# The second block's output product cut into three parts of K, with the mixers beside two of them

### Which function is being tuned?

```python
q, k, v, f, hy = split_projection(h @ w_in[l])
...
a = neighbourhood_attention(heads(q), heads(k), heads(v), kc_h, vc_h, na_rpb[l])
y = merge_groups(a, fourier_mix(f),
                 hyena_mix(hy, hy_conv_w[l], hy_conv_b[l], hyena_kernel_spectrum(L, *filt), hy_bias[l]),
                 mix_norm_g[l])
x = x + g1 * (y @ w_out[l])
...
x = x + g2 * conv_gated_mlp(modulate(rmsnorm(x, norm2_g[l]), sh2, sc2), *ffn)
```

### What does the change do?

The second part of the product is cut in two, `outb` for the Fourier tiles of K (8 to 11) and `outc` for the hyena tiles (12 to 15), 8 blocks of one chunk each, both in the three-pass form. The mixers run beside `outa` and all of `outb`, at 1.6 steps a chunk. PE no longer waits for the Fourier result and its norm's square root ahead of `outb`. `outc` is evacuated by one operation for each tile; ACT squares the two tiles of a block together behind the next block's chunk.

```diff
-RHY = 2.2
+RHY = 1.6
...
-        made(plan("outb", "w_out_2", 8, 8, cols(0, 2048, 256), "v", 2))
+        made(plan("outb", "w_out_2", 8, 4, cols(0, 2048, 256), "v"))
+        made(plan("outc", "w_out_2", 12, 4, cols(0, 2048, 256), "v"))
...
+        def last_part_v(e, g, q, t, what):
+            e.wait_ge(*mm.at("tile", g, q))
+            e.scalar_tensor_tensor(XT[:, t, :], tile_of(g, q), MOD[:, 32 + t, 0:1], XT[:, t, :], MUL,
+                                   ADD).then_inc(*ev_v.up((what, g), ("x", "out2", t)))
...
-            product_done(e, "outb")
+            product_done(e, "outc")
...
-            e.wait_ge(*fou.a.at("y", 3))
-            e.wait_ge(*mgd.a.at("rt", 8))
-            product = gemm_wide_p(e, PL["outb"], GX[:, 8:16, :], lambda e, k: e.wait_ge(*mgd.v.at("lo", 8 + 4 * (k // 4))))
-            side.beside(part(product, 2), RHY)
+            side.beside(gemm_p(e, PL["outb"], [(GH[:, 8:12, :], GL[:, 8:12, :])], lambda e, k: e.wait_ge(*mgd.v.at("lo", 8))), RHY)
             side.rest()
-            made(product)
+            made(gemm_p(e, PL["outc"], [(GH[:, 12:16, :], GL[:, 12:16, :])], lambda e, k: e.wait_ge(*mgd.v.at("lo", 12))))
...
-            product = stream(e, lo_to, 2, PL["outb"],
-                             lambda e, g, q, t, what: add_v(e, "out2", g, q, t, what, lambda t: MOD[:, 32 + t, 0:1]))
-            side.beside(part(product, 2), RHY)
+            side.beside(stream(e, lo_to, 2, PL["outb"], first_part_v), RHY)
...
-            made(product)
+            made(stream(e, lo_to, 2, PL["outc"], last_part_v))
...
-            product = stream(e, hi_to, 3, PL["outb"], None, lambda e, t: squares_a(e, "out2", t, ACA[:, :], SQA, "acc"))
-            side.beside(part(product, 2), RHY)
+            side.beside(stream(e, hi_to, 3, PL["outb"]), RHY)
...
-            made(product)
-            for t in range(13, 16):
+            def block_squares(e, block):
+                for t in (2 * block, 2 * block + 1):
+                    squares_a(e, "out2", t, ACA[:, :], SQA, "acc")
+
+            made(stream(e, hi_to, 3, PL["outc"], None, block_squares))
+            for t in range(14, 16):
```

### Where does the old version spend its time?

The page is one execution under the profiler, slowest core; times in us unless marked ns, Lnnn a source line. Parts: engine busy times, 40 slices in busy tenths (PEclk is TensorE's granted clock), DMA queues, the critical chain, the costliest instruction groups (busy, mean ns, idle before and its releaser), DMA issues.

```text
span 3073.2 us, 52303 instructions
## 1 busy us (share of the span) xinstructions
PE 2982.8 (97%) x21930; PEld 2640.9 (86%) x21930; DVE 2095.6 (68%) x2868; ACT 1414.6 (46%) x1977; POOL 237.0 (8%) x201
## 2 busy tenths in 40 slices
PE   8999999999999999999999999999999999999998
PEld 7898888887888888888888899889877888888887
DVE  6485774744755687888878985565677666666666
ACT  5342452533544573544535554444335445444443
POOL 1100321110100110000000310010010000000002
PEclk9999999999999999999999999999999999999999
DMA  7554566756744668888888877755345565665564
GB/s 249 170 166 134 162 204 198 231 184 196 240 151 147 214 182 280 276 277 276 276 277 272 280 231 232 225 149 171 115 127 158 183 191 175 200 189 182 179 188 133
DMA packets 527580, 619.94 MB, mean 202 GB/s; under 512 B 19450, under 2 KB 443541, under 8 KB 525984
## 3 DMA queue, kind: packets, MB, share of 16 engines
q1 hardware_dynamic: 518672, 586.31, 61.6%
q0 software_dynamic: 3344, 23.78, 2.2%
q10 hardware_dynamic: 5328, 6.49, 0.6%
HBM read 608.12 MB, written 8.39 MB: 201 GB/s over the span
## 4 chain that ended last, share of the span: by engine, by line
PE 81%; DVE 5%; ACT 2%; issue 1%; DMA 1%; POOL 0%; ACTq 0%; POOLq 0%; DVEq 0%
PE psum L601 37%; PE psum L602 19%; PE psum L570 4%; PE psum L572 4%; PE psum L573 4%; PE psum L635 2%; PE psum L637 2%; PE psum L638 2%; DVE wlo L527 1%; PE psum L1820 1%; PE psum L702 1%; PE psum L2051 0%; PE psum L2273 0%; PE psum L2532 0%; PE psum L2033 0%
## 5 line engine op out<-in xcount | busy, mean ns | idle before, releaser
L520 ACT ACTIVATE whi<-wraw 128x1024 fp32r<-128x1024 f32 (+1 forms) x948 | 978.1, 1034 | 996.3 <-PE psum L602 692.9
L527 DVE TENSOR_TENSOR wlo<-wraw,whi 128x1024 fp32r<-128x1024 f32 (+1 forms) x948 | 1154.4, 1233 | 252.9 <-ACT whi L520 252.6
L601 PE MATMUL psum<-g,whi 128*128 128x512 f32 x2816 | 997.5, 396 | 10.8 <-DVE g L2572 4.1
L601 PE MATMUL psum<-h,whi 128*128 128x512 f32 x2240 | 792.2, 395 | 2.5 <-DVE wlo L527 1.5
L602 PE MATMUL psum<-g,wlo 128*128 128x256 f32 x2816 | 787.8, 280 | 0.0
L601 PEld LDWEIGHTS psum<-g,whi 128*128 128x128 f32 x2816 | 529.9, 188 | 139.4 <-issue 8.4
L602 PE MATMUL psum<-h,wlo 128*128 128x256 f32 x2240 | 634.5, 283 | 0.0
L602 PEld LDWEIGHTS psum<-g,wlo 128*128 128x128 f32 x2816 | 530.0, 188 | 0.5
L601 PEld LDWEIGHTS psum<-h,whi 128*128 128x128 f32 x2240 | 422.1, 188 | 100.7 <-DVE wlo L527 2.2
L602 PEld LDWEIGHTS psum<-h,wlo 128*128 128x128 f32 x2240 | 422.5, 189 | 0.2
L570 PE MATMUL psum<-h,whi 128*128 128x256 f32 x1040 | 304.8, 293 | 24.6 <-DVE h L954 13.7
(11 more groups left out here) (484 smaller groups left out, 3218.8 us busy)
## 6 DMA issues: line engine op xcount, KB each, us to landing
wraw<-in_ffn_w SPq DMA_DIRECT2D x256, 512.0 KB, 5.0
wraw<-in_w_in SPq DMA_DIRECT2D x204, 512.0 KB, 3.7
wraw<-in_ada_w SPq DMA_DIRECT2D x192, 512.0 KB, 4.3
wraw<-in_ffn_w_up SPq DMA_DIRECT2D x160, 512.0 KB, 3.6
wraw<-in_w_out SPq DMA_DIRECT2D x64, 512.0 KB, 3.6
wraw<-in_ffn_w_down SPq DMA_DIRECT2D x64, 512.0 KB, 4.3
wraw<-in_xattn_wk SPq DMA_DIRECT2D x32, 512.0 KB, 4.4
wraw<-in_xattn_wv SPq DMA_DIRECT2D x32, 512.0 KB, 5.5
```

Of the source, the lines that this page charges most:

```text
L520: e.activation(high(i), raw(i), ACT.Copy).then_inc(*hi.up(i))
L527: e.tensor_tensor(low(i), raw(i), high(i).bitcast(F32), SUB).then_inc(*lo.up(i))
L601: e.matmul(both_of(g, j), w_hi[:, kk, s:s + 128], X[:, k, :], start=k == 0, stop=False, skip_group_check=True)
```

### How fast was the old version?

| | us |
|---|---|
| median of 3 runs | 3074.02 (3073.05 to 3077.04) |
| profiled execution, its own time | 3074.98 |
| its span, first to last instruction | 3073.2 |
| PE busy | 2982.8 (97%) |
| DVE busy | 2095.6 (68%) |
| ACT busy | 1414.6 (46%) |
| POOL busy | 237.0 (8%) |

### What did the forecast say?

PE bounds the kernel, busy 2982.8 of 3073.2 us. Terms 1.3 + 0.85 + 0 + 0.9 - 0.1 + 0 = +2.95 us gave a median of 3076.9, stated as 3077.0, range 3073.0 to 3082.0.

### Did it help?

Run time stayed within half a per cent, up by 0.16%.

The changed kernel takes 3079.42 us (median of 20 runs, 3073.04 to 3085.40), the kernel before 3074.82 in the same comparison (20 runs). The ratio is 1.0016, with an interval of 1.0009 to 1.0022: 4.9 us slower, between 2.8 and 6.8. In a later comparison the same kernel had 1.0012 (1.0003 to 1.0021). So it is slower, by less than 0.2%, as forecast in kind (3077.0, 3 us more than before). The two new terms are near their forecast size (0.7 and 0.6 for 0.85 and 0.9), and the clock adds about another 1.6 us where a rival had put it.

A forecast was written before the change was run, and what follows sets the result against it.

The forecast's parts named there:

- The two new terms: PE's wait at order 1's first DFT step, +0.85 us, and the longer wait ahead of `outc`, +0.9 us.
- The form: 16 chunks of `outb` and `outc` go from wide to three-pass form, 0.08 us each: +1.3 us.
- The first DFT step: Hyena's order 1: the step right behind the last transpose waits for ACT's copy, +0.85 us, bounds 0 and 1.9.
- The first inverse: Hyena's order 1: PE's wait of 3.2 us for DVE stays, 0 us, bounds -0.3 and +0.9.
- the prediction's own sign of being wrong: Wrong if the 3.2 or 4.5 us wait is gone, the clock is low elsewhere, or PE waits in `outc`.
- The first chunk of `outc`: PE's wait for the hyena features grows as DVE's cut comes a chunk later: +0.9 us, bounds 0 and +2.0.
- The clock behind it: Behind the wait ahead of `outc` the clock falls as before: -0.1 us, bounds -2.4 and 0.
- The end: `outc` and its last block: evacuation, splits, squares and sums all fit, 0 us, bounds -0.3 and +0.6.
- The rival that DVE falls behind in `outc`: POOL's sums hold back DVE's splits, PE waits for low parts: 5.8 us more, 3082.7; chance 0.10.
- The rival that the waits vanish: The wider spread covers the waits at the inverse and ahead of `outc`: 3066 us; chance 0.06.
- the second rival: The clock falls at order 1's inverse as well: 2.4 us more, 3079.4; chance 0.14.

The follow-up runs named there:

- e6: Changed kernel with DVE's scaling and cut of the hyena features both behind `outb` chunk 7; ratio to the kernel before 1.0015.
- e4: Changed kernel with DVE's scaling and cut of the hyena features in one side step behind `outb` chunk 6; ratio to the kernel before 1.0016.
- e3: Changed kernel with `outb` and `outc` in the wide form, evacuation in two operations and the earlier waits for the Fourier result; ratio to the kernel before 1.0034.
- the clean pair: Second profiles of the unchanged changed kernel and kernel before, neither losing clock at the first Fourier step; stage 151.36 against 147.24 us.
- e9: Changed kernel with 1.66 side steps a chunk instead of 1.6; ratio to the kernel before 0.9987.
- e5: e2 with DVE's scaling one chunk after the norm's sum and its cut one chunk after that; ratio to the kernel before 0.9975.
- e1: Changed kernel with 2.2 side steps a chunk instead of 1.6; ratio to the kernel before 1.0013.
- e10: Changed kernel with 1.68 side steps a chunk instead of 1.6; not timed, stage 148.8 us.
- e2: e1 with one more empty step between the second DFT step and the inverse of hyena's order 1; ratio to the kernel before 0.9984.

### Why was the prediction right, and where not?

**The form: right.** 2.88 against 2.80 us a chunk, +1.3. The Trainium skill (TensorE: Matmul & The Clock Gate, Back-to-back issue gap) would make it 0.3, an estimate from its fixed part per matmul, which the page gives for an isolated gap; the starts of both profiles do not agree with that.

**The first DFT step: right.** 0.69 measured for 0.85 forecast (0.93 by PE's starts: 1.29 us from these transposes to the DFT step, where transposes with a chunk behind them take 0.36). ACT was free when the transposes ended, as argued, and the copy started 0.64 us after the transposes did.

**The first inverse: the wait right, the clock not.** The wait is 3.23 where 3.22 was the earlier trace rows, and the evacuation lies under POOL's addition as said. But the step that costed this place at nothing took no price for the clock, which I had left to a rival at 2.4 us and a chance of 0.14. The clock did fall in both profiles of the changed kernel: in the first the inverse took 1.94 us from start to start instead of 1.54 and the chunk behind it 4.29 instead of 3.06, together 1.6. This term of the sum was mis-sized: 0 forecast, 1.6 measured. My ground, 1.00 in that wait before, was one profile. By the prediction's own sign of being wrong, a low clock elsewhere in the stage, this part of it was wrong. That the median, 3079.42, meets that rival's 3079.4 is luck: the kernel before stood 0.8 us above the median that the forecast was built on, and the loss was 1.6.

**The first chunk of `outc`: right.** The wait grew by 0.6 (0.9 forecast), and e6 and e4 together show that DVE's order around the cut is what sets it: 3.58 when DVE evacuates before it waits for the square root, which is the forecast's lower bound.

**The clock behind it: right that it falls, loose in size.** The loss was 1.4 and 2.2 us in the two profiles against 2.5 and 2.4 before, so -1.1 and -0.2 for a forecast of -0.1.

**The end: right.** From the last matmul of the product to the MLP's first it is 6.61 us in both kernels. The rival that DVE falls behind in `outc` did not happen; e3, with 9.39, shows that it does when a tile needs two operations.

**Sum.** For the clean pair 1.3 + 0.7 + 0.6 + 1.6 - 0.2 = 4.0 of 4.1 us measured (4.2 with the copy by its starts). Without the clock at the inverse it is 2.4 where the prediction had 2.95. The rival that the waits vanish was wrong for this schedule, and e9 and e5 show what it lacked: a second chunk ahead of the inverse, and DVE's evacuation ahead of its wait. The ends of the range are not quite what its terms give: 3077.0 - 2.4 with the lower bounds (0.85, 0.3, 0.9 and 0.3 less) is 3072.2, not 3073.0, and the second rival with the upper bounds of the two new waits (1.05 and 1.1 more) is 3081.6, not 3082.0. The result lies inside either way.

### What carries over to other kernels?

When side work is laid beside a product by a rate, count where each producer and consumer fall and how many chunks lie between; a rate that only spreads the work more thinly can leave the same single chunk over each wait, and 0.06 of a step can decide. Then look, for each wait, at what is queued behind it on the waiting engine: with accumulation blocks of one chunk, an in-order engine that stands at another group's result holds banks that TensorE needs two chunks later. Put the evacuation ahead of that wait first, and only then move the consumer.

### What did the runs show that was not expected?

The clock fell behind a wait of 3.2 us in eight profiles of changed kernels (the changed one twice, e1 twice, e4, e6, e10, and e3 with 3.8), and in neither profile of the kernel before, though e1 has the same steps around that wait. The loss was 1.5 to 1.7 us in seven of them and 3.0 in the first of e1. Behind a wait of 2.1 on the evacuation the clock fell in e2 and e10, which lost 1.5 and 1.6 us, and stayed at 1.00 in e9. Behind the wait of 2.0 to 2.1 at the first Fourier step, which has the same work ahead of it in every kernel, it fell in eight profiles of twelve (e10 waits only 0.5 there); the kernel before, and the changed one, have one profile of either kind. That equal waits end differently agrees with the Trainium skill (TensorE: Matmul & The Clock Gate, What's actually happening), by which the gate's observation runs free of the kernel. Whether eight against two at the inverse is more than such chance was not settled; an expected price for a wait of this length should hold some of it.
